# Small loads and the bias path on ScalarE's queue, and a new order of the last two expert gathers

## The diff under test

The sync queue now issues only x, the ring pieces, the memory and the output. The small loads and the whole bias path are issued from ScalarE's instruction stream, among its computations. The copy of x for the residual (x_own) is made on TensorE and ScalarE behind the hf projection instead of ahead of it, in another PSUM bank. The last two expert columns, not one, are gathered in halves: both u halves, then both v halves. The vector engine's loop loses its special case for the last column.

```diff
-USES = [("same", [3], ...), ("bias", [7], ...), ("x_own", [5], "x_own_read", 1), ("hf", [1, 2], ...), ("ssx", [0], ...),
+USES = [("same", [3], ...), ("bias", [7], ...), ("hf", [1, 2], ...), ("ssx", [0], ...), ("x_own", [4], "x_own_read", 1),

         @block.sync
             sp.dma_start(x_sb[:, 0:4], xT[:, 0:4]).then_inc(S("x_here0"), 16)
-            sp.dma_start(pack[:, :], packed).then_inc(S("pack_here"), 16)
             sp.dma_start(x_sb[:, 4:KD], xT[:, 4:KD]).then_inc(S("x_here1"), 16)
-            sp.wait_ge(S("relb_neg"), 1)
-            sp.dma_start(relb[0:BUCKETS, :], rel_bias).then_inc(S("bias_in_here"), 16)
-            sp.dma_start(onehot_sb[0:BUCKETS + 1, :], onehot).then_inc(S("bias_in_here"), 16)
...
-            for n in range(2):
-                load(n)
-            sp.dma_start(few_sb[0:4, :], few).then_inc(S("few_here"), 16)
-            sp.wait_ge(S("bias_read"), 1)
-            sp.dma_start(own_rows.ap(), rows[...]...).then_inc(S("rows_out"), 16)
-            sp.dma_start(past_rows.ap(), rows[...]).then_inc(S("rows_out"), 16)
-            for n in range(2, 4):
-                load(n)
-            sp.wait_ge(S("rows_out"), 32)
-            for j in range(MB_J):
-                (two skewed reads, own and past, into e["bias"])
-            sp.dma_start(near_sb[0:OWN], near_mask).then_inc(S("near_here"), 16)
-            for n in range(4, 12):
+            for n in range(12):
                 load(n)

         @block.gpsimd
-                if n < NSEL - 1:
+                if n < NSEL - LAST:                       # LAST = 2
                     gather(ring[:, slot(n)], experts, l["eidx"][:, n:n + 1], g_here[n % SLOTS])
                 else:
-                    gather(ring[:, slot(n), 0:D], halves, l["last_idx"][:, 0:1], g_here[n % SLOTS])
-                    gather(ring[:, slot(n), D:2 * D], halves, l["last_idx"][:, 1:2], S("last_v_here"))
+                    gather(ring[:, slot(n), 0:D], halves, l["last_idx"][:, 0, ...], g_here[n % SLOTS])
+            for i in range(LAST):
+                gather(ring[:, slot(NSEL - LAST + i), D:2 * D], halves, l["last_idx"][:, 1, i:i + 1], S(f"last_v_here{i}"))

         @block.tensor
-            (x_own: 8 small products into one bank)
             pe.wait_ge(S("xg_ready"), 2)
             project("hf", xg, T)
             (ssx: the sum of squares)
+            (x_own: 8 small products into one bank)
...
-                if n == NSEL - 1:
-                    pe.wait_ge(S("last_v_here"), 16)
+                if n >= NSEL - LAST:
+                    pe.wait_ge(S(f"last_v_here{n - NSEL + LAST}"), 16)

         @block.scalar
+            act.dma_start(pack[:, :], packed).then_inc(S("pack_here"), 16)
+            act.dma_start(onehot_sb[0:BUCKETS + 1, :], onehot).then_inc(S("bias_in_here"), 16)
+            act.wait_ge(S("relb_neg"), 1)
+            act.dma_start(relb[0:BUCKETS, :], rel_bias).then_inc(S("bias_in_here"), 16)
+            act.dma_start(few_sb[0:4, :], few).then_inc(S("few_here"), 16)
+            act.dma_start(near_sb[0:OWN], near_mask).then_inc(S("near_here"), 16)
             nc.scalar.preload_act_table_set("natural_log_exp_and_others")
             (squares of x, copy of the bias rows as before)
+            act.wait_ge(S("bias_read"), 1)
+            act.dma_start(own_rows.ap(), rows[...]...).then_inc(S("rows_out"), 16)
+            act.dma_start(past_rows.ap(), rows[...]).then_inc(S("rows_out"), 16)
-            (x_own copy)
             (exponential of the gates' lower bounds)
+            act.wait_ge(S("rows_out"), 32)
+            for j in range(MB_J):
+                (two skewed reads, own and past, into e["bias"])
             act.wait_ge(S("ssx_full"), 1)
             inverse_root(rx[:, :], bank("ssx", T), D).then_inc(S("ssx_read"), 1)
+            (x_own copy)

         @block.vector
             for n in range(NSEL):
-                if n == NSEL - 1:
-                    coefficients(n - 1)
                 (wait for u, dot product)
-                if 0 < n < NSEL - 1:
+                if n:
                     coefficients(n - 1)
             coefficients(NSEL - 1)
```

More of the change, by code:

```diff
@@ L47 @@
 SLOTS = 14
+LAST = 2
 STAGES = 2
@@ L65 @@
 PACK_COLS = sum(c for _, c in PACK)
-USES = [("same", [3], "same_read", 1), ("bias", [7], "bias_read", 1), ("x_own", [5], "x_own_read", 1), ("hf", [1, 2], "hf_read", 2),
-        ("ssx", [0], "ssx_read", 1),
+USES = [("same", [3], "same_read", 1), ("bias", [7], "bias_read", 1), ("hf", [1, 2], "hf_read", 2),
+        ("ssx", [0], "ssx_read", 1), ("x_own", [4], "x_own_read", 1),
         ("hq", [5], "hq_read", 1), ("r0", [3], "r0_read", 1), ("mk", [1, 2], "mk_read", 2), ("hqT", [6], "hqT_read", 1), ("rxT", [0], "rxT_read", 1),
@@ L164, in build_layer @@
                  ("fv", STAGES, PK), ("pos", 8), ("ab", 2, 8), ("abf", 2, 8), ("eq", 2, 8, PK),
-                 ("IJ", 2, 8), ("ef", 8), ("eidx", NSEL), ("last_f", 2), ("last_idx", 2), ("w", NSEL), ("wm", 2, STAGES), ("dots", NSEL),
+                 ("IJ", 2, 8), ("ef", 8), ("eidx", NSEL), ("last_f", 2, LAST), ("last_idx", 2, LAST), ("w", NSEL), ("wm", 2, STAGES), ("dots", NSEL),
                  ("act", NSEL), ("cd", 4, OWN), ("junk", D), ("ln", T), ("y", T)]
@@ L207, in build_layer @@
                   "mem_here", "out_done", "ones_ready", "restart_ones", "pool_ready", "f_ready", "k_ready",
-                  "eidx_ready", "last_v_here", "bias_full", "xg_ready", "sum_sq_ready", "ssx_full", "S_full", "Q_ready",
+                  "eidx_ready", *[f"last_v_here{i}" for i in range(LAST)], "bias_full", "xg_ready", "sum_sq_ready", "ssx_full", "S_full", "Q_ready",
                   "KF_ready", "far_full", "KN_ready", "near_full", "S_prob", "AT_ready", "O_full", "mem_ready", "PV_full",
@@ L245, in load @@
                     sp.dma_start(ring[:, n % SLOTS], weights[n]).then_inc(w_here[n % SLOTS], 16)
-            for n in range(2):
-                load(n)
-            sp.dma_start(few_sb[0:4, :], few).then_inc(S("few_here"), 16)
-            sp.wait_ge(S("bias_read"), 1)
-            sp.dma_start(own_rows.ap(), rows[0:MB_H, 0:ROW_OWN].unsqueeze(1).to_broadcast([MB_H, OWN, ROW_OWN])).then_inc(S("rows_out"), 16)
-            sp.dma_start(past_rows.ap(), rows[0:MB_H, ROW_OWN:ROW]).then_inc(S("rows_out"), 16)
-            for n in range(2, 4):
-                load(n)
-            sp.wait_ge(S("rows_out"), 32)
-            for j in range(MB_J):
[L257 to L262, removed]
-            sp.dma_start(near_sb[0:OWN], near_mask).then_inc(S("near_here"), 16)
-            for n in range(4, 12):
+            for n in range(12):
                 load(n)
@@ L287, in gather @@
                 pool.indirect_dma_start(dst, None, table, bass.IndirectOffsetOnAxis(ap=index.bitcast(u32), axis=0)).then_inc(here, 16)
+            halves = experts.rearrange("n (h d) -> (n h) d", h=2)
             for n in range(NSEL):
@@ L295, in _ @@
                     pool.wait_ge(g_used, before - PIECES + 1)
-                if n < NSEL - 1:
+                if n < NSEL - LAST:
                     gather(ring[:, slot(n)], experts, l["eidx"][:, n:n + 1], g_here[n % SLOTS])
                 else:
-                    halves = experts.rearrange("n (h d) -> (n h) d", h=2)
-                    gather(ring[:, slot(n), 0:D], halves, l["last_idx"][:, 0:1], g_here[n % SLOTS])
-                    gather(ring[:, slot(n), D:2 * D], halves, l["last_idx"][:, 1:2], S("last_v_here"))
+                    gather(ring[:, slot(n), 0:D], halves, l["last_idx"][:, 0, n - NSEL + LAST:n - NSEL + LAST + 1], g_here[n % SLOTS])
+            for i in range(LAST):
+                gather(ring[:, slot(NSEL - LAST + i), D:2 * D], halves, l["last_idx"][:, 1, i:i + 1], S(f"last_v_here{i}"))
         @block.tensor
@@ L388, in _ @@
             mm(ps[0:MB_H, 0:ROW], relb[0:BUCKETS + 1, :], onehot_sb[0:BUCKETS + 1, :], True, True).then_inc(S("bias_full"), 1)
+            pe.wait_ge(S("xg_ready"), 2)
+            project("hf", xg, T)
+            ps = open_banks("ssx")[0]
+            pe.wait_ge(S("ones_ready"), 1)
+            pe.wait_ge(S("sum_sq_ready"), 1)
+            mm(ps[:, 0:T], ones[:, :], sum_sq[:, :], True, True).then_inc(S("ssx_full"), 1)
             ps = open_banks("x_own")[0]
@@ L394, in _ @@
             last.then_inc(S("x_own_full"), 1)
[L395 to L400, removed]
             project_own("hq", own_x)
@@ L595, in _ @@
             nc.scalar.activation(rows[0:MB_H, :], banks[BANKS_OF["bias"][0]][0:MB_H, 0:ROW], ACT.Copy).then_inc(S("bias_read"), 1)
-            act.wait_ge(S("x_own_full"), 1)
-            nc.scalar.activation(x_own[:, :], banks[BANKS_OF["x_own"][0]][:, 0:T], ACT.Copy).then_inc(S("x_own_read"), 1)
+            act.wait_ge(S("bias_read"), 1)
+            act.dma_start(own_rows.ap(), rows[0:MB_H, 0:ROW_OWN].unsqueeze(1).to_broadcast([MB_H, OWN, ROW_OWN])).then_inc(S("rows_out"), 16)
+            act.dma_start(past_rows.ap(), rows[0:MB_H, ROW_OWN:ROW]).then_inc(S("rows_out"), 16)
```

(16 more changed lines are left out.)

## What the kernel has to compute

```python
h = rmsnorm(x, ln_mix)
hq, hf, hi, hg, mq, mk, mv, ga, gb = split(h @ w_in)
ya = hgrn2(hq, hf, hi, hg, lb, hg_norm)
yb = moba(mq, mk, mv, rel_bias)              # softmax(q k / 8 + bias[bucket(distance)])
x = x + (sigmoid(ga) * (ya @ w_up_a) + sigmoid(gb) * (yb @ w_up_b)) @ w_out
x = x + cross_attn(rmsnorm(x, ln_cross), rmsnorm(mem, ln_mem), wq, wk, wv, wo)
h = rmsnorm(x, ln_ffn)
e_idx, w = top16(h @ w_query, sub_keys)      # 16 experts per head and token
act = gelu(einsum('td,thkd->thk', h, u[e_idx]))
x = x + einsum('thk,thkd->td', w * act, v[e_idx])
return rmsnorm(x, ln_final)
```

## The kernel as it stood

| what | before |
| --- | --- |
| time, median of 3 | 297.8 us |
| time of the profiled execution | 298.36 us |
| span in its profile (slowest core, core 2) | 296.2 us |
| spans of the eight cores | 291.1 to 296.2 us |
| TensorE busy | 184.9 us (62%) |
| VectorE busy | 114.2 us (39%) |
| ScalarE busy | 42.2 us (14%) |
| moved by DMA, mean rate | 94.22 MB, 318 GB/s |
| packets on the hardware queues, on the software queue | 60.41 MB, 33.56 MB |
| chain that ended last: DMA, TensorE | 56%, 21% of the span |

### Profiler output for the unedited kernel

How to read it: one execution, slowest core, us unless ns; L and a number is a source line. 1 busy time by engine, 2 the same in 40 slices (tenths; PEclk the granted TensorE clock), 3 DMA queues, 4 the chain that set the end, 5 groups by cost and what they waited for, 6 DMA issues and landing times.

```text
span 296.2 us, 3894 instructions; the slowest of 8 cores (291.1 to 296.2 us)
## 1 busy us (share of the span) xinstructions
PE 184.9 (62%) x1616; PEld 98.7 (33%) x1616; DVE 114.2 (39%) x274; ACT 42.2 (14%) x111; POOL 37.4 (13%) x43
## 2 busy tenths in 40 slices
PE   0799899359999996847788468403037542423334
PEld 0488687144475453401574216101001100000001
DVE  0810688306105031100310105704999735354363
ACT  2300313101015321111101102000031100000003
POOL 2000010000000000000000000772027753200000
PEclk9999999855999999985979956755555555555557
DMA  6988999999999999999999999799999999999970
GB/s 132 323 229 277 323 337 344 343 354 343 345 343 339 334 333 325 339 326 356 344 345 350 325 361 333 271 311 331 340 340 329 344 351 343 339 349 343 333 280 21
DMA packets 14622, 94.22 MB, mean 318 GB/s; under 512 B 2239, under 2 KB 2824, under 8 KB 3596
## 3 DMA queue, kind: packets, MB, share of 16 engines
q1 hardware_dynamic: 9852, 60.41, 61.1%
q0 software_dynamic: 4752, 33.56, 33.0%
HBM read 93.76 MB, written 0.20 MB: 317 GB/s over the span
## 4 chain that ended last, share of the span: by engine, by line
DMA 56%; PE 21%; another core or an unknown queue 6%; SPq 6%; DVE 5%; issue 3%; ACT 2%; POOL 1%; DVEq 0%; ACTq 0%
DMA ring<-in_weights 32%; DMA ring<-in_experts,arena 20%; PE bank L319 18%; SPq L245 3%; DMA onehot_sb<-in_onehot 2%; DMA past_rows<-rows 1%; DVE arena L944 1%; PE bank L569 1%; POOL ring L287 1%; DVE arena L875 1%; SPq L262 1%; PE bank L423 1%; SPq L260 1%; PE bank L471 1%
## 5 line engine op out<-in xcount | busy, mean ns | idle before, releaser
L319 PE MATMUL bank<-ring,arena 128*32 128x256 f32 (+3 forms) x704 | 69.4, 415 | 18.8 <-DMA ring<-in_weights 13.7
L569 PE MATMUL bank<-ring,arena 128*32 128x256 f32 x256 | 34.4, 635 | 52.5 <-DVE arena L936 51.8
L287 POOL DMA_INDIRECT ring<-in_experts,arena x33 | 34.9, 1058 | 177.2 <-DVE arena L919 141.5
L944 DVE SCALAR_TENSOR_TENSOR arena<-ring,arena 128x1024 f32<-128x1024 f32 x32 | 39.1, 1223 | 28.9 <-DMA ring<-in_experts,arena 28.8
L319 PEld LDWEIGHTS bank<-ring,arena 128*32 128x32 f32 (+1 forms) x704 | 32.7, 127 | 51.1 <-issue 27.0
L569 PEld LDWEIGHTS bank<-ring,arena 128*32 128x32 f32 x256 | 6.6, 141 | 80.1 <-DVE arena L936 77.6
L319 PE MATMUL bank<-arena,ring 128*128 128x256 f32 x128 | 31.1, 408 | 1.9 <-DMA ring<-in_weights 1.9
L319 PEld LDWEIGHTS bank<-arena,ring 128*128 128x128 f32 x128 | 26.3, 207 | 6.5 <-issue 2.4
L319 PE MATMUL bank<-ring,xg 128*32 128x256 f32 x192 | 15.7, 466 | 10.0 <-DMA ring<-in_weights 7.9
L711 ACT ACTIVATE arena<-arena 128x1 f32<-128x1 f32 x32 | 6.5, 203 | 67.0 <-DVE arena L944 65.8
L319 PEld LDWEIGHTS bank<-ring,xg 128*32 128x32 f32 x192 | 6.1, 125 | 17.8 <-DMA ring<-in_weights 9.3
(11 more groups left out here) (172 smaller groups left out, 152.3 us busy)
## 6 DMA issues: line engine op xcount, KB each, us to landing
ring<-in_weights SPq DMA_DIRECT2D x54, 1024.0 KB, 31.7
x_sb<-in_xT SPq DMA_DIRECT2D x2, 512.0 KB, 7.1
mem_sb<-in_mem SPq DMA_DIRECT2D x1, 1024.0 KB, 29.9
ring<-in_subkeys SPq DMA_DIRECT2D x2, 512.0 KB, 31.9
ring<-in_experts,arena POOLq DMA_INDIRECT x33, 26.7
arena<-past_rows SPq DMA_DIRECT2D x4, 56.0 KB, 7.2
out<-arena SPq DMA_DIRECT2D x1, 128.0 KB, 2.0
pack<-in_packed SPq DMA_DIRECT2D x1, 93.5 KB, 7.2
```

What stands on the lines that cost most here:

```text
L287: pool.indirect_dma_start(dst, None, table, bass.IndirectOffsetOnAxis(ap=index.bitcast(u32), axis=0)).then_inc(here, 16)
L319: return nc.tensor.matmul(o, lhsT, rhs, start=start, stop=stop)
L569: last = nc.tensor.matmul(y[j * OWN:(j + 1) * OWN, 0:T].rearrange("p (b c) -> p b c", c=P), l["cd"][:, n % 4, :], v[:, j], start=False, st ...
L944: STT(out=l["junk"], in0=ring[:, slot(n), 0:D], scalar=1.0, in1=l["H"], op0=ALU.mult, op1=ALU.mult, accum_out=l["dots"][:, n:n + 1]).then_ ...
```

## Measured

Run time stayed within half a per cent, down by 0.43%.

| what | before | after |
| --- | --- | --- |
| time, median (35 runs each) | 298.03 us | 296.7 us |
| ratio after to before, 95% interval | | 0.9957 (0.9941 to 0.9973) |
| profiled execution: time, span of the slowest core | 298.36, 296.2 us | 298.27, 294.8 us |
| spans of the eight cores | 291.1 to 296.2 us | 292.4 to 294.8 us |
| mean of the eight spans | 293.8 us | 293.2 us |

The kernel is faster by 1.3 us (0.43%), where 4.2 were forecast. The last two lines are worked out from the DMA packets of one trace each: there the gathers land no earlier, and the work behind the last byte is 0.8 us shorter. The two traced executions are only 0.1 us apart. The one after was 1.6 us above its median, and its mean span of 293.2 us compares with 292.5 over all runs of the new kernel, so part of the gain of 1.3 us is not in this pair.

What follows compares the result with a forecast made beforehand. The prediction took the kernel to be bound by its weight stream where the change acts first, with DMA engines full at 338 GB/s from 28 to 60 us. It summed 297.8 - 3.0 - 1.2 = 293.6 us, range 291.2 to 297.0.

Steps and rivals of the forecast that it cites:

- That the stream has a gap, and that bytes landed earlier can be used: From 14 to 28 us the weight stream is broken, 102 GB/s at first; TensorE waits 9.8 us for ring pieces.
- The size of the gap: From 14 to 28 us the stream lacks 4.4 us, idle engine shares are 2.4 us; a gain of 3.0 us was taken.
- The rest being small packets that stay: From 14 to 28 us, missing stream of 4.4 us beyond the engines' 2.4 us idle was put down to remaining small packets.
- A shift of the stream should reach the end: The rate stays near 340 GB/s to the expert gathers, so the 3.0 us gained early should reach the kernel's end.
- The tail: Last two expert columns: with u halves ahead, both dot products finish while v halves land, same bytes, gaining 1.2 us.
- The way to end slower: Bias transfers beside large packets delay ScalarE's inverse root, gates and attention beyond TensorE's slack: about 300 us; slower chance 0.10.
- the x_own work that was moved behind hf: About 1.1 us of extra matmuls behind hf was claimed to fit into TensorE's 9.8 us of waits.

## Review

### Why the prediction was mostly wrong

The prediction was a gain of 4.2 us, 3.0 by a fuller weight stream and 1.2 by the order of the last gathers. Measured were 1.3 us (ratio 0.9957, 0.9941 to 0.9973). The time lies in the range that was given, but "faster by over 0.5%" had been given 0.77, and the change is 0.43%. That the time fell inside the range is luck: of the 3.0 us for the stream about 0.5 came.

**The main cause of the small gain.** The bias path's small packets no longer run in a gap of the stream but beside it, and the idle time that comes in behind takes back most of what the fuller stream brings. With these packets replaced by one plain load of 256 KB, the otherwise unchanged new kernel took 295.36 us beside a before of 298.48, ratio 0.9889: by the ratios 2.0 us (1.2 to 2.8) less than the new kernel with them. The idle time of the DMA engines behind 28 us was 3.1 us before, 5.5 after, and 2.8 without the small packets. Of the 2.0 us some 0.7 is the packets' own time, which they cost before the change as well (1.7 us of the 16 engines then, 1.8 after, 1.0 for the plain load). No run took them out of the kernel before. The plain load also spares ScalarE its wait, but that wait moved to a later place changed nothing that the time shows (0.9963).

**That the stream has a gap, and that bytes landed earlier can be used: right.** The rate from 14 to 18 us rose from 102 to 316 GB/s. With the gap put back the new kernel came out at 1.0020 of before, 1.9 us slower than without it.

**The size of the gap: too large.** It was taken from the slowest core as 3.0 us, between 4.4 us of missing bytes and 2.4 us of idle engines. Its busy share of 0.62 from 14 to 18 us was the third lowest; over all eight cores the engines were idle for 1.3 us between 14 and 28 us, and 1.6 us went away ahead of 28 us. In bytes the new kernel was ahead by 0.7 MB at 28 us, or 2.1 us at 340 GB/s.

**"The rest being small packets that stay": the step that failed.** It put the price of moving them beside the stream at nothing. Their own time on the engines did stay, but the time until they are through did not. The 256 packets of 252 bytes that write the rows to DRAM ran within 1.6 us in the gap (13.2 to 14.8 us on core 0); beside the stream they took 13.3 us (16.4 to 29.7). The reads, 512 packets of 128 and 896 bytes, ran from 23 to 28 us before and from 36 to 54 us after. In the stretch of the writes an 8 KB packet took 0.43 us of its engine, and 13.3 us are 31 of these: about what 32 small packets on one of 8 engines cost if each waits for one large one. The Trainium skill, "DMA: Bandwidth & Descriptors", section "Why a DMA increments its semaphore by 16 and not by 1", says that a DMA goes to the largest number of engines up to 16 that divides the slowest dimension of both its sides, here 8 rows, so 8 engines. The 13.3 us fit that, but the trace does not say which engine moved a packet. Of the 0.7 MB by which the new kernel was ahead at 28 us, 0.25 MB were left at 50 us (0.7 us at 340 GB/s). At 160 us it was still 0.26 MB, and in the traces the last gather byte landed at 287.2 us for 287.1: the rest is lost behind 160 us.

**"A shift of the stream should reach the end": not beside the small packets.** Behind 28 us, 2.4 us of idle time came in: 0.6 from 28 to 60 us, 0.5 from 160 to 210 us where the weights end and the gathers begin, 0.7 as the gathers run out, 0.5 elsewhere. Two more runs point the same way: the gap put back held about 4.9 us of idle time and cost 1.9 (1.0 to 2.8), and half of four pieces left out freed 4.1 us of the engines and brought 1.7 (0.6 to 2.8). Without the small packets a shift does come through: the kernel with the plain load was 1.6 MB (4.7 us) ahead at 28 us of the one with the gap put back, on the same chip, and its last gather byte landed 3.7 us earlier. As the gathers run out, one core's rate stood at 25 GB/s for 1.5 us, the share of one engine or so, where before it fell to nothing in 2.5 us. That some engines lag after the small packets, and all others wait for them at the end, fits the extra 0.7 us there, which is found in all four kernels with the small writes beside an unbroken stream (2.0 to 2.4 us), and in none of the others (1.3 to 1.6 us). This lag, and the 0.5 us from 160 to 210 us, are argued and not shown.

**The tail: right in kind, 0.8 us for 1.2.** From the last gather byte to the end it is 5.9 us for 6.7. The products are done by then, but TensorE still has a whole column behind the last byte (on core 7 the byte lands at 289.0 us, and TensorE does the last two columns from 288.5 to 290.6). By the time, the new order put into the kernel before alone could not be told from nothing (0.9996, 0.9977 to 1.0014), and neither could the change of the queues alone (0.9993, 0.9972 to 1.0013). If the tail is 0.8 us of the 1.3, the stream is left with about 0.5, where 3.0 were forecast. The traced pair shows the 0.8 and not the 0.5, as its new kernel ran 1.6 us above its median.

**The way to end slower: it happened, and no cost of it is seen.** ScalarE waited 16 us for the bias rows to be written, did the inverse root 7.1 us late, and TensorE stood idle for 5.6 us. But TensorE had 9.8 us of waits for pieces before, and 2.1 after. With ScalarE's wait and reads moved behind the inverse root, the inverse root came back to 31 us and the waits for pieces to 9.1, and the ratio was 0.9963 (0.9939 to 0.9987), no better than with it late. So the longer round trip was foreseen rightly, and it stayed within TensorE's slack. Nothing shows a cost of the x_own work that was moved behind hf either, but no run took it alone.

### What to carry to other kernels

A gap in a stream of large transfers is not all waste: look at which small packets run in it, and estimate their round trip again beside a full stream. Here it came out near one large packet's time for each small one on its engine, if 8 engines share them. That would make their number, and not their bytes, what counts, so fewer and larger packets, or more rows to spread them over, are worth a try before such a transfer is moved to another queue; no run here tried either. Read the idle share of the DMA engines over all cores, up to the very end, ahead of counting a filled gap as a gain.

### What the runs showed of the hardware

- Small transfers issued from ScalarE are held up by large ones issued from the sync queue: the 256 packets of 252 bytes took 13.3 us beside the stream and 1.6 us in its gap. "DMAs initiated by the scalar, sync or gpsimd engine will ultimately run on the same 16 DMA engines and interleave with each other", says the Trainium skill, "DMA: Bandwidth & Descriptors", section "Issuing engines are not separate DMA queues"; the trace agrees, as the small packets' 13.3 us lie within the stream's.
- With half of four pieces left out, packets of 4 KB took 266 ns against 394 for 8 KB within one stretch, 68% of the time for half of the bytes, and the rate of one core fell to 156 to 197 GB/s as they came in.
- In the new kernel TensorE idled for 5.6 us ahead of mk. Its mean granted clock from 28 to 60 us was 0.83 of full speed, between its two levels of 1.2 and 2.4 GHz (0.94 before), and 0.81 from 60 to 150 us (0.86 before), on the slowest cores. In the latter stretch it was busy for 82.3 us of 90, against 74.3 before. No run changed the clock alone. The kernel with the reads moved later had a mean clock of 0.73 over its runs, against 0.71 for the new kernel, and by the ratio the same time, give or take 0.9 us. The DMA engines idled for only 1.0 us between 28 and 160 us. So a cost is not seen.
